# First attention of a two-block model: values as the stationary side, weights scaled before they are turned

**Profiler page.** How to read it: one execution, slowest core, us unless ns; L and a number is a source line. 1 busy time by engine, 2 the same in 40 slices (tenths; PEclk the granted TensorE clock), 3 DMA queues, 4 the chain that set the end, 5 groups by cost and what they waited for, 6 DMA issues and landing times.

```text
span 2594.1 us, 35799 instructions
## 1 busy us (share of the span) xinstructions
PE 2419.8 (93%) x13374; PEld 1680.5 (65%) x13375; DVE 1385.1 (53%) x2715; ACT 1005.3 (39%) x1853; POOL 78.1 (3%) x133
## 2 busy tenths in 40 slices
PE   6999969999999999999979999999999999997999
PEld 3767854444444444444458887888888877876888
DVE  5677733222322222222267777786775666654685
ACT  3645521111111111111145555654654656554553
POOL 0000010000000000000000000000001000000000
PEclk8999979999999999999989999999999999998999
DMA  8763659999999999999966554555555545441553
GB/s 306 250 210 115 217 210 417 416 417 418 417 418 417 417 417 417 418 417 418 417 217 195 183 178 160 192 182 181 193 187 177 181 114 130 141 111 49 164 189 118
DMA packets 310739, 673.75 MB, mean 260 GB/s; under 512 B 8484, under 2 KB 235983, under 8 KB 277728
## 3 DMA queue, kind: packets, MB, share of 16 engines
q1 hardware_dynamic: 307424, 663.66, 68.6%
q0 software_dynamic: 3200, 8.53, 2.2%
HBM read 670.51 MB, written 1.12 MB: 259 GB/s over the span
## 4 chain that ended last, share of the span: by engine, by line
PE 67%; DVE 8%; SPq 8%; DMA 6%; ACT 6%; issue 4%; DVEq 0%; ACTq 0%
PE PS L368 23%; PE PS L369 11%; PE PS L1326 11%; SPq L1126 8%; PE PS L1348 5%; DMA RING<-in_moe_w 5%; PE PS L376 5%; PE PS L1313 3%; DVE WS L322 3%; PE PS L377 2%; ACT WS L318 2%; PE PS L1300 2%; PE PS L1897 1%; PE PS L1920 1%; PE PS L1885 1%
## 5 line engine op out<-in xcount | busy, mean ns | idle before, releaser
L368 PE MATMUL PS<-HN,WS 128*128 128x512 f32 x1952 | 707.7, 406 | 23.8 <-DVE WS L322 19.9
L322 DVE TENSOR_TENSOR WS<-RAW,WS 128x1024 fp32r<-128x1024 f32 (+1 forms) x452 | 539.7, 1205 | 160.3 <-ACT WS L318 155.1
L369 PE MATMUL PS<-HN,WS 128*128 128x256 f32 x1952 | 551.0, 282 | 0.0
L318 ACT ACTIVATE WS<-RAW 128x1024 fp32r<-128x1024 f32 (+1 forms) x452 | 461.6, 1034 | 84.7 <-PE PS L369 70.5
L1326 PE MATMUL PS<-RING,XG 128*64 128x512 f32 x2048 | 450.6, 595 | 26.7 <-DMA RING<-in_moe_w 16.0
L368 PEld LDWEIGHTS PS<-HN,WS 128*128 128x128 f32 x1952 | 372.8, 191 | 120.9 <-DVE WS L322 22.9
L369 PEld LDWEIGHTS PS<-HN,WS 128*128 128x128 f32 x1952 | 374.5, 192 | 0.3
L1326 PEld LDWEIGHTS PS<-RING,XG 128*64 128x64 f32 x2048 | 147.1, 137 | 316.1 <-issue 278.9
L1469 DVE TENSOR_SCALAR GLU<-PS 128x256 f32<-128x256 f32 x64 | 27.2, 425 | 433.5 <-PE PS L1326 433.5
L368 PE MATMUL PS<-MI,WS 128*128 128x512 f32 x704 | 246.6, 396 | 0.0
L1348 PE MATMUL PS<-RING,AT 128*64 128x512 f32 x1024 | 226.8, 594 | 14.8 <-ACT AT L1239 14.8
(11 more groups left out here) (342 smaller groups left out, 2641.3 us busy)
## 6 DMA issues: line engine op xcount, KB each, us to landing
RING<-in_moe_w SPq DMA_DIRECT2D x192, 2048.0 KB, 25.8
RAW<-in_ffn_w_in SPq DMA_DIRECT2D x88, 1024.0 KB, 5.2
RAW<-in_attn_w_qkv SPq DMA_DIRECT2D x36, 1024.0 KB, 5.1
RAW<-in_ffn_w_out SPq DMA_DIRECT2D x32, 1024.0 KB, 5.0
RAW<-in_w_ada SPq DMA_DIRECT2D x24, 1024.0 KB, 7.8
RAW<-in_w_in SPq DMA_DIRECT2D x22, 1024.0 KB, 5.2
RAW<-in_ffn_w_out SPq DMA_DIRECT2D x16, 768.0 KB, 4.2
RAW<-in_conv_w_in SPq DMA_DIRECT2D x12, 1024.0 KB, 5.2
```

The costliest lines, as they stand in the source:

```text
L318: act_f(split_tile(0, n), raw_tile(n), ACT.Copy).then_inc(hi_done, 1)
L322: vec.tensor_tensor(split_tile(1, n), raw_tile(n), split_tile(0, n).bitcast(f32), ALU.subtract).then_inc(lo_done, 1)
L368: nc.tensor.matmul(both, hi[:, k, :], x2[:, :, kx, :], start=start, stop=False)
L369: ins = nc.tensor.matmul(half, lo[:, k, :], x2[:, 0, kx, :], start=False, stop=stop)
```

**Timings so far.**

| | us |
|---|---|
| median of 3 runs | 2597.1 (2596.91 to 2597.57) |
| the profiled execution | 2596.02, span 2594.1 |
| TensorE busy in the span | 2419.8 (93%) |
| VectorE busy | 1385.1 (53%) |
| ScalarE busy | 1005.3 (39%) |

**Computes.**

```python
def swa_sink_attention(q, k, v, sinks):          # 256 tokens, 16 heads of 64, 4 key/value heads
    ...
    s = s - slopes * dist.astype(jnp.float32)
    s = jnp.where(valid[None, :, None, None], s, -jnp.inf)
    ...
    m = jnp.maximum(jnp.max(s, axis=-1, keepdims=True), sink)
    p = jnp.exp(s - m)
    denom = jnp.sum(p, axis=-1, keepdims=True) + jnp.exp(sink - m)
    o = jnp.einsum('bnkgqc,bnckd->bnqkgd', (p / denom).astype(v.dtype), v_band)
    return o.reshape(B, S, Q_DIM)

def first_block(...):
        ...
        proj = h @ w_in[layer] + b_in[layer]
        xr, gr, q, k, v, gate_r, gate_a = jnp.split(proj, split_points, axis=-1)
        ...
        y_att = swa_sink_attention(...)
        merged = (jax.nn.sigmoid(gate_r) * (y_rnn @ w_o_rnn[layer])
                  + jax.nn.sigmoid(gate_a) * (y_att @ w_o_attn[layer]))
        ...
```

**Change tried.** The product of a unit's weights and the values has the values as its stationary side, so that its output has the head's 64 dimensions on the partitions and the queries along the row. Two heads lie one above the other in a bank, and four units (two heads, two halves of queries) fill a tile of 128 x 256, which ScalarE copies out whole (`KEPT_AT`). The turning of outputs on TensorE goes away, and the split into high and low part reads the kept copy in SBUF. As the queries no longer lie on the partitions of the output, the scale goes on the exponentials: VectorE waits for a unit's sums in the same step as its maximum, behind the copy of the unit before, inverts, and scales the 128 x 128 or 128 x 256 weights in place (`invert`). TensorE's turning of the weights waits for that and no longer for the exponential alone.

```diff
--- before.py
+++ after.py
@@ -534,7 +534,7 @@
         tables_at = ra.o
         KD = ra("KD", [KV, S])
         VT = ra("VT", [TT, KV * HD])
-        OT = ra("AOT", [TT, D])
+        OT = ra("AOT", [DC, S])
         rt = Region(tables_at)
         RB = rt("RB", [N_GROUPS * HEADS])
         OH = rt("OHB", [N_GROUPS, 384])
@@ -560,6 +560,7 @@
         NU = 2 * HEADS
         XR_AT, K_AT, V_AT, Q_AT = 0, 8, 10, 12
         FIRST = 14
+        KEPT_AT = {FIRST + 4 * m + 6: m for m in range(DC)}
         O_AT = {36: 0, 37: 1, 38: 2, 39: 3, 40: 4, 41: 5, 45: 6, 49: 7}
         Norm.count += 1
         Norm.splits += 1
@@ -650,6 +651,10 @@
                 if s == 15:
                     act.wait_ge(sem("half_tanh"), DC)
                     act_f(T1[:, :, :], T1[:, :, :], ACT.Sqrt).then_inc(sem("rnn_act"), 1)
+                if s in KEPT_AT:
+                    m = KEPT_AT[s]
+                    act.wait_ge(sem("a_pv"), 4 * m + 4)
+                    act_f(OT[:, m, :], bank[7][:, 0:S], ACT.Copy).then_inc(sem("a_kept"), 1)
                 if 0 <= s - FIRST < NU:
                     exp(s - FIRST)
                 if s == 29:
@@ -664,8 +669,8 @@
                     act_f(YRH[:, :, :], T1[:, :, :], ACT.Copy).then_inc(sem("rnn_act"), 1)
                 if s in O_AT:
                     m = O_AT[s]
-                    act.wait_ge(sem("o_T"), m + 1)
-                    act_f(YAH[:, m, :], bank[5][:, 0:S], ACT.Copy).then_inc(sem("ya_hi"), 1)
+                    act.wait_ge(sem("a_kept"), m + 1)
+                    act_f(YAH[:, m, :], OT[:, m, :], ACT.Copy).then_inc(sem("ya_hi"), 1)
                 if s == 46:
                     act.wait_ge(evacuated, win.t0 + win.T)
                     act_f(PROJ[:, 28:44, :], PROJ[:, 28:44, :], ACT.Sigmoid).then_inc(sem("merge_gates"), 1)
@@ -786,7 +791,7 @@
 
             def turn_keys(u):
                 b = u % 2
-                pe.wait_ge(sem("a_exp"), u + 1)
+                pe.wait_ge(sem("a_scaled"), u + 1)
                 if u == 0:
                     pe.wait_ge(sem("v_ready"), 1)
                 else:
@@ -798,22 +803,13 @@
             def weigh(u):
                 x, b = u // 2, u % 2
                 pe.wait_ge(sem("a_ET"), u + 1)
-                if u:
-                    pe.wait_ge(sem("a_out"), u)
+                if u >= 4:
+                    pe.wait_ge(sem("a_kept"), u // 4)
+                h = slice(64 * (x % 2), 64 * (x % 2) + 64)
                 for kb in range(b + 1):
-                    last = nc.tensor.matmul(bank[7][:, 0:HD], ET[b][:, kb * P:(kb + 1) * P],
-                                            VT[:, kb, x // 4 * HD:(x // 4 + 1) * HD], start=kb == 0, stop=kb == b)
+                    last = nc.tensor.matmul(bank[7][h, b * P:(b + 1) * P], VT[:, kb, x // 4 * HD:(x // 4 + 1) * HD],
+                                            ET[b][:, kb * P:(kb + 1) * P], start=kb == 0, stop=kb == b)
                 last.then_inc(sem("a_pv"), 1)
-
-            def turn_out(m):
-                pe.wait_ge(sem("a_out"), 4 * m + 4)
-                if m:
-                    pe.wait_ge(sem("ya_lo"), m)
-                else:
-                    pe.wait_ge(sem("ada_taken"), 6)
-                for tt in range(TT):
-                    last = nc.tensor.transpose(bank[5][:, tt * P:(tt + 1) * P], OT[:, tt, m * P:(m + 1) * P], IDENT)
-                last.then_inc(sem("o_T"), 1)
 
             def behind(s):
                 if s < N_GROUPS:
@@ -832,8 +828,6 @@
                     turn_keys(s - FIRST - 1)
                 if 0 <= s - FIRST - 2 < NU:
                     weigh(s - FIRST - 2)
-                if s in O_AT:
-                    turn_out(O_AT[s])
 
             for j in range(ADA_FIRST):
                 ada(j)
@@ -925,6 +919,14 @@
                 o.link(vec.tensor_reduce(m, ES[b][:, 0:n], AX.X, ALU.max, negate=True))
                 TTN(m, m, SINK[:, 1, x:x + 1], ALU.min).then_inc(sem("a_max"), 1)
 
+            def invert(u):
+                b = u % 2
+                dve.wait_ge(sem("a_sink"), u + 1)
+                o.link(TTN(STAT[:, 3, b:b + 1], STAT[:, 1, b:b + 1], STAT[:, 2, b:b + 1], ALU.add))
+                o.link(vec.reciprocal(STAT[:, 4, b:b + 1], STAT[:, 3, b:b + 1]))
+                e = ES[b][:, 0:(b + 1) * P]
+                TS(e, e, STAT[:, 4, b:b + 1], None, ALU.mult).then_inc(sem("a_scaled"), 1)
+
             def take_weights(u):
                 b = u % 2
                 n = (b + 1) * P
@@ -932,15 +934,6 @@
                 if u >= 2:
                     dve.wait_ge(sem("a_pv"), u - 1)
                 vec.tensor_copy(ET[b][:, 0:n], bank[6][:, 0:n]).then_inc(sem("a_ET"), 1)
-                dve.wait_ge(sem("a_sink"), u + 1)
-                o.link(TTN(STAT[:, 3, b:b + 1], STAT[:, 1, b:b + 1], STAT[:, 2, b:b + 1], ALU.add))
-                o.mark(vec.reciprocal(STAT[:, 4, b:b + 1], STAT[:, 3, b:b + 1]))
-
-            def out(u):
-                x, b = u // 2, u % 2
-                dve.wait_ge(sem("a_pv"), u + 1)
-                o.wait()
-                TS(OT[:, b, x * HD:(x + 1) * HD], bank[7][:, 0:HD], STAT[:, 4, b:b + 1], None, ALU.mult).then_inc(sem("a_out"), 1)
 
             def behind(s):
                 if 1 <= s < 1 + DC:
@@ -963,8 +956,8 @@
                     peak(s - FIRST)
                 if 0 <= s - FIRST - 1 < NU:
                     take_weights(s - FIRST - 1)
-                if 0 <= s - FIRST - 2 < NU:
-                    out(s - FIRST - 2)
+                if 0 <= s - FIRST < NU:
+                    invert(s - FIRST)
                 if s == 29:
                     dve.wait_ge(sem("rnn_act"), 2)
                     STT(T1[:, :, :], T1[:, :, :], 1.0, GR, ALU.add, ALU.mult).then_inc(sem("gelu_in"), 1)
@@ -985,7 +978,7 @@
                 if s in O_AT:
                     m = O_AT[s]
                     dve.wait_ge(sem("ya_hi"), m + 1)
-                    TTN(YAL[:, m, :], bank[5][:, 0:S], YAH[:, m, :].bitcast(f32), ALU.subtract).then_inc(sem("ya_lo"), 1)
+                    TTN(YAL[:, m, :], OT[:, m, :], YAH[:, m, :].bitcast(f32), ALU.subtract).then_inc(sem("ya_lo"), 1)
 
             def gate_rnn(t):
                 g = PROJ[:, 28 + t, :]
```

**Effect.** New time over old: 1.0051, so slower.

The changed kernel takes 2612.1 us (2606.3 to 2621.4) where the kernel before takes 2597.0 us. The medians lie 15 us apart; the ratio of the two kernels over all runs is 1.0051, with a 95% interval of 1.0028 to 1.0073, that is 7 to 19 us. It is slower, clear of the noise. The forecast was 2599.0 us, with a range up to 2607.0.

The account below looks back on a forecast made before the run. A ScalarE-VectorE loop was taken to set the first attention's pace, TensorE close behind. About +2.7 us at some nine steps, less about 0.8 from the last turnings, gave +1.9 us: 2599.0 us, range 2592.5 to 2607.0.

Parts of the forecast that it names:

- VectorE's part of the loop: First attention, ScalarE-VectorE loop setting the pace: VectorE's share hardly grows, as it had 0.52 us of waiting for rounded weights.
- the earlier steps hide the delay: Earlier attention steps: extra work on TensorE or VectorE hides the later turning of the weights, so no loss shows there.
- The later turning of the weights: Each unit: sum, reciprocal and scaling delay the weights' turning 0.6 us for one key block, about 0.9 for two.
- nine steps: Attention steps without an output turning or other work: about 0.3 us each shows over some nine, +2.7 us.
- The gain from the turnings: TensorE in the attention: output turnings go away, saving 0.39 us at each of eight steps.
- the last turnings: Last output turnings, where TensorE is the bound: their removal gives back about 0.8 us.
- a delay that shows in all 32 units: Rival for the attention: 0.4 us lost in every unit, about 2610 us; no own chance, slower overall 0.24.

**Why the prediction was wrong.**

The change made the kernel slower by about 15 us, and the forecast was +1.9 us. What the profiles can place of it lies in the attention: from the evacuation of projection tile 16 to that of tile 50, called the stretch here, the kernel before took 163.60 us, the changed one 175.32. Four causes, taken away one after another, make up these 11.72 us:

| taken away, each on top of the last | stretch, us | clock | worth, us |
|---|---|---|---|
| nothing (the changed kernel) | 175.32 | 0.97 | |
| the wait for the copy out of the bank (copy one step earlier) | 172.87 | 0.95 | 2.45 |
| the 64-column stationary sides (values twice side by side, 128 columns) | 167.71 | 0.97 | 5.16 |
| TensorE's wait for the scaled weights (turning behind the exponential) | 166.76 | 0.96 | 0.95 |
| VectorE's wait for the sums within the step (sums one step later) | 163.49 | 0.97 | 3.27 |
| the kernel before | 163.60 | 0.97 | -0.11 |

In the kernels of the last two edits the division of the weights is left out, so only this stretch is read from them. Each value comes from one profile, and two profiles of the changed kernel differ by 1.1 us. The granted clock of the stretch is 0.97 in the changed kernel, behind the second edit, behind the fourth and in the kernel before, so two sums are free of it: 7.61 us for the new weighing (copy and sides) and 4.22 us for the scaling ahead of the turning (the two waits). How each splits is less sure. The profile with the early copy, at 0.95, was 0.77 us behind the changed kernel before their programs differ; without these the copy is worth some 3.2 us and the sides some 4.4, by estimate.

- **The main cause, the new weighing, was put at nothing.** The prediction counted the turnings of outputs that TensorE loses, 0.39 us at each of eight steps, and gave the new weighing (the product of weights and values) no cost. Together with the wait for its bank it cost 7.61 of the 11.72 us, and as far as the two can be told apart the larger part is the shape of its stationary side. The old way had stationary sides of 128 x 128 in both the turning of the weights and the weighing; the new one puts a side of 128 x 64 behind the turning. From the turning to the first product of the next tile the time went from 0.41 to 0.73 us for a unit of one key block (128 keys) and from 0.53 to 0.84 us for one of two, and so in every one of the 32 units and not at eight steps. With the values doubled to 128 columns and the moving side left as long as the change made it, it was 0.42 and 0.53 us again, and the stretch shorter by 5.16 us. Thirty-two times 0.31 us would be 9.9 us by estimate; why only half of that reached the stretch was not traced. The Trainium skill, "TensorEngine Tiling (Array Packing)", section "Key Properties", states that changing the tiling mode, not just the tile, drains TensorE. The traces agree with such a pause on the way in and out of the narrow side, 0.3 us for both; the page gives no figure.
- **The hand-back of the bank was missed.** The prediction did not ask when the next unit may write where the finished tile lies. ScalarE's copy stands behind the rounding of a weight tile, and at seven steps TensorE waited for it, up to 1.1 us and 4.5 us in all. With the copy one step earlier, where ScalarE waits for VectorE anyway, this wait was gone and the stretch 2.45 us shorter. The steps with a copy had lost 7.4 us against the kernel before, which made it look like the main cause; less than half of that came back.
- **That VectorE's part of the loop "hardly grows" failed.** The prediction took it from a wait that VectorE had. The 0.52 us of waiting for the rounded weights were there in the step that was looked at. But the new order makes VectorE wait for the unit's sums 32 times, 19.6 us in all, and in the steps with whole-tile operations of the recurrence VectorE has no slack. With the sums taken one step later the stretch was 3.27 us shorter.
- **That the earlier steps hide the delay failed.** By tile 32 the changed kernel was 5.2 us behind already. With the copy early it was 4.6 us behind there, with the sides 128 columns wide as well 1.7, and with the sums one step later 0.5: those steps too were held by TensorE or by VectorE, and both had become longer.
- **The later turning of the weights was seen, but is the smallest term.** The chain of sum, reciprocal and scaling was sized right (0.16, 0.16 and 0.28 to 0.35 us). TensorE's wait for it, which was to cost 2.7 us at nine steps, is worth 0.95 us, 0.82 of it in the first step of the stretch. The scaling alone, put into the kernel before, took 5.84 us in the stretch at a clock of 0.95, and the whole kernel 1.0025 of its time; in what parts TensorE's wait and VectorE's order made these was not separated there.
- **The gain from the turnings was right and drowned.** With all four losses taken away the lag behind the kernel before still stood at 0.95 us at tile 47, and it fell to -0.11 us by tile 50, where the prediction had looked for 0.8 us from the last turnings. With the copy early and the sides wide, TensorE is busy 145.81 us over the stretch for 151.05; the turnings explain 3.1 us of these 5.2.

The rival that the prediction named, a delay that shows in all 32 units at 0.4 us each, gave 2610 us and came near in size. That is luck: its reason, the later turning, is the smallest of the four causes.

Three things stay open. The causes overlap: with the 128-column sides and the copy left where the change put it, the stretch took 176.21 us, nothing gained. That kernel was 1.3 us ahead of the changed one up to tile 40 and lost it again where the clock fell to 0.83 over two stretches of 10 us, behind waits of 1.14 and 0.74 us for the copy, which had become two operations. So the values of the table hold in its order, and the copy and the sides are best read as one sum. The 3 us by which the medians differ beyond the 11.72 are not placed. And the totals of single profiles do not follow the stretch closely: with the early copy the total stayed at 2612.8 us though the stretch was shorter, and the unchanged rest of the program took from 2311.7 to 2325.2 us in different profiles. Why it did was not looked into.

**What to carry to other kernels.**

When an operand order is turned round, cost the new instructions by their shapes and by what stands before and behind them on TensorE, in every unit, before counting what the turning-round saves: here a stationary side of 64 columns between sides of 128 took 0.3 us each time, against 0.39 us saved once for every four units. Ask of every buffer who hands it back and behind what that operation stands in its engine's program, and of every new in-step wait whether it falls on steps in which the engine has other work to do. Several small losses of this kind add up to more than the one that is easy to see; a run for each, read over the same stretch of the trace, tells them apart where the total time cannot, if the granted clock over that stretch is read beside it: a difference of 0.02 in it blurred the split between two of the causes here.

**What was not expected of the hardware.**

- A matmul pair with a 128 x 64 stationary side between 128 x 128 ones cost 0.32 us more from its predecessor to its successor (0.73 for 0.41 us), though its own record is only 0.1 us longer (0.43 for 0.33), and the same products with a 128 x 128 side took 0.42 us, as the old ones did.
- Waits of about a microsecond on TensorE were followed by a lower granted clock at some steps and not at others of one execution. With the wide sides and the late copy it was 0.83 over 250 to 260 us, behind waits of 0.72 and 1.14 us, and 0.83 over 270 to 280 us, behind waits of 0.58 and 0.74 us; but from 180 to 200 us, with the longest wait for the copy, 1.41 us, it was 1.00.
